# The state buffer of a chunked scan: chunk index outermost, channel groups innermost

## What was changed

The state buffer keeps its place, size and type. Its index order goes from (real or imaginary, group, lane, chunk) to (real or imaginary, chunk, lane, group). In the scan, one step's elements of a lane were 4 bytes wide and 792 bytes apart from group to group (132 bytes from lane to lane); they become runs of 32 groups next to each other, and of 96 elements where three lanes go together. The scan's small tiles `zz`, `q12` and `a8` are turned in the same way. The copies in and out of the buffer ran along the chunks, 4 bytes apart; they now step by 768 bytes from chunk to chunk. The rows of the final states come out in another order, which the host's unpacking follows. VectorE also waits once for its own instructions before the first fill.

```diff
-        self.zz = sb("zz", [128, 2, 32, 3], F32)
-        self.q12 = sb("q12", [128, 2, 2, 32, 3], F32)
-        self.a8 = sb("a8", [128, 2, 2, 32, 3], F32)
+        self.zz = sb("zz", [128, 2, 3, 32], F32)
+        self.q12 = sb("q12", [128, 2, 2, 3, 32], F32)
+        self.a8 = sb("a8", [128, 2, 2, 3, 32], F32)
...
-        self.Xp = X[:, 0:25344].bitcast(F32).rearrange("p (r g l k) -> p r g l k", r=2, g=32, l=6)
-        self.Xq = X[:, 0:25344].bitcast(F32).rearrange("p (r a k) -> p r a k", r=2, k=33)
+        self.Xp = X[:, 0:25344].bitcast(F32).rearrange("p (r k l g) -> p r k l g", r=2, k=33, l=6)
+        self.Xq = X[:, 0:25344].bitcast(F32).rearrange("p (r k a) -> p r k a", r=2, k=33)
+        self.Xe = X[:, 0:25344].bitcast(F32).rearrange("p (r k l g) -> p r g l k", r=2, k=33, l=6)
...
-                copy(K.Xq[0:64, ri, 6 * g0:6 * g0 + 12, 1:33], K.bank(2 * pair + ri)[0:64, 0:384].rearrange("q (a k) -> q a k", k=32),
+                copy(K.Xe[0:64, ri, g0:g0 + 2, :, 1:33], K.bank(2 * pair + ri)[0:64, 0:384].rearrange("q (g l k) -> q g l k", g=2, l=6),
...
-            copy(K.Sb[blk % 2][0:64, ri].rearrange("q g (l k) -> q (g l) k", k=32), K.Xq[0:64, ri, 24 * blk:24 * blk + 24, 0:32], "SbF", h, blk)
+            copy(K.Sb6[blk % 2][0:64, ri], K.Xe[0:64, ri, 4 * blk:4 * blk + 4, :, 0:32], "SbF", h, blk)
...
-                e.tensor_copy(out=K.Xp[64:128, ri, g0:g0 + 2, 0:2, 1:33], in_=p[:, :, 0:2, ::-1]).then_inc(*q.up())
-                e.tensor_copy(out=K.Xp[64:128, ri, g0:g0 + 2, 2:6, 1:33], in_=p[:, :, 5:1:-1, ::-1]).then_inc(*q.up("XB", h, blk, pair, ri))
+                e.tensor_copy(out=K.Xe[64:128, ri, g0:g0 + 2, 0:2, 1:33], in_=p[:, :, 0:2, ::-1]).then_inc(*q.up())
+                e.tensor_copy(out=K.Xe[64:128, ri, g0:g0 + 2, 2:6, 1:33], in_=p[:, :, 5:1:-1, ::-1]).then_inc(*q.up("XB", h, blk, pair, ri))
...
             for k in range(32):
-                e.tensor_tensor(out=zz, in0=K.Xp[:, :, :, ls, k], in1=K.Xp[:, :, :, ls, k + 1], op=ALU.add).then_inc(*q.up())
+                e.tensor_tensor(out=zz, in0=K.Xp[:, :, k, ls, :], in1=K.Xp[:, :, k + 1, ls, :], op=ALU.add).then_inc(*q.up())
                 q.wait_own()
-                e.tensor_tensor(out=K.q12[:, :, :, :, 0:nl], in0=K.a8[:, :, :, :, 0:nl], in1=zz2, op=ALU.mult).then_inc(*q.up())
+                e.tensor_tensor(out=K.q12[:, :, :, 0:nl, :], in0=K.a8[:, :, :, 0:nl, :], in1=zz2, op=ALU.mult).then_inc(*q.up())
                 q.wait_own()
-                e.tensor_tensor(out=K.Xp[:, :, :, ls, k + 1], in0=K.q12[:, 0, :, :, 0:nl], in1=K.q12[:, 1, ::-1, :, 0:nl], op=ALU.add).then_inc(*q.up())
+                e.tensor_tensor(out=K.Xp[:, :, k + 1, ls, :], in0=K.q12[:, 0, :, 0:nl, :], in1=K.q12[:, 1, ::-1, 0:nl, :], op=ALU.add).then_inc(*q.up())
                 q.wait_own()
...
-            e.tensor_copy(out=K.Sb6[blk % 2][64:128, ri, :, 0:2, ::-1], in_=K.Xp[64:128, ri, gs, 0:2, 0:32]).then_inc(*q.up())
-            e.tensor_copy(out=K.Sb6[blk % 2][64:128, ri, :, 5:1:-1, ::-1], in_=K.Xp[64:128, ri, gs, 2:6, 0:32]).then_inc(*q.up("SbB", h, blk))
+            e.tensor_copy(out=K.Sb6[blk % 2][64:128, ri, :, 0:2, ::-1], in_=K.Xe[64:128, ri, gs, 0:2, 0:32]).then_inc(*q.up())
+            e.tensor_copy(out=K.Sb6[blk % 2][64:128, ri, :, 5:1:-1, ::-1], in_=K.Xe[64:128, ri, gs, 2:6, 0:32]).then_inc(*q.up("SbB", h, blk))
...
+    q.wait_own()
     for blk in range(8):
         xb(0, blk)
     scan(0)
```

More of the change, by code:

```diff
@@ L490, in fin_t @@
                 take(b)
-                e.transpose(K.bank(b)[0:96, 0:128], K.Xq[:, ri, 96 * tr:96 * tr + 96, 32], K.identf[:]).then_inc(*q.up("finT", h, i))
+                e.transpose(K.bank(b)[0:96, 0:128], K.Xq[:, ri, 32, 96 * tr:96 * tr + 96], K.identf[:]).then_inc(*q.up("finT", h, i))
                 frees[b] = [("fo", h, i)]
@@ L1316, in xb @@
                 p = K.bank(2 * pair + ri)[64:128, 0:384].rearrange("q (g l k) -> q g l k", g=2, l=6)
-                e.tensor_copy(out=K.Xp[64:128, ri, g0:g0 + 2, 0:2, 1:33], in_=p[:, :, 0:2, ::-1]).then_inc(*q.up())
-                e.tensor_copy(out=K.Xp[64:128, ri, g0:g0 + 2, 2:6, 1:33], in_=p[:, :, 5:1:-1, ::-1]).then_inc(*q.up("XB", h, blk, pair, ri))
+                e.tensor_copy(out=K.Xe[64:128, ri, g0:g0 + 2, 0:2, 1:33], in_=p[:, :, 0:2, ::-1]).then_inc(*q.up())
+                e.tensor_copy(out=K.Xe[64:128, ri, g0:g0 + 2, 2:6, 1:33], in_=p[:, :, 5:1:-1, ::-1]).then_inc(*q.up("XB", h, blk, pair, ri))
     def scan(h):
         g0 = 32 * h
-        e.tensor_copy(out=K.a8[:, 0], in_=K.A8[:, 0, g0:g0 + 32].unsqueeze(1).unsqueeze(3).to_broadcast([128, 2, 32, 3])).then_inc(*q.up())
-        e.tensor_copy(out=K.a8[:, 1, 0], in_=K.A8[:, 1, g0:g0 + 32].unsqueeze(2).to_broadcast([128, 32, 3])).then_inc(*q.up())
+        e.tensor_copy(out=K.a8[:, 0], in_=K.A8[:, 0, g0:g0 + 32].unsqueeze(1).unsqueeze(1).to_broadcast([128, 2, 3, 32])).then_inc(*q.up())
+        e.tensor_copy(out=K.a8[:, 1, 0], in_=K.A8[:, 1, g0:g0 + 32].unsqueeze(1).to_broadcast([128, 3, 32])).then_inc(*q.up())
         q.wait_own()
@@ L1327, in scan @@
             q.wait_ge("SbF", 0, 7)
-        e.memset(K.Xp[:, :, :, 0:2, 0], 0.0).then_inc(*q.up())
-        e.tensor_copy(out=K.Xp[:, :, :, 2, 0], in_=K.h0[:, :, g0:g0 + 32]).then_inc(*q.up())
+        e.memset(K.Xp[:, :, 0, 0:2, :], 0.0).then_inc(*q.up())
+        e.tensor_copy(out=K.Xp[:, :, 0, 2, :], in_=K.h0[:, :, g0:g0 + 32]).then_inc(*q.up())
         for blk in range(8):
@@ L1337, in scan @@
             if s:
-                e.tensor_scalar_mul(out=K.Xp[:, :, :, l0, 0], in0=K.Xp[:, :, :, l0 - 1, 32], scalar1=K.keep[:, 0:1]).then_inc(*q.up())
+                e.tensor_scalar_mul(out=K.Xp[:, :, 0, l0, :], in0=K.Xp[:, :, 32, l0 - 1, :], scalar1=K.keep[:, 0:1]).then_inc(*q.up())
                 q.wait_own()
-            zz = K.zz[:, :, :, 0:nl]
-            zz2 = zz.unsqueeze(1).to_broadcast([128, 2, 2, 32, nl])
+            zz = K.zz[:, :, 0:nl, :]
+            zz2 = zz.unsqueeze(1).to_broadcast([128, 2, 2, nl, 32])
             for k in range(32):
-                e.tensor_tensor(out=zz, in0=K.Xp[:, :, :, ls, k], in1=K.Xp[:, :, :, ls, k + 1], op=ALU.add).then_inc(*q.up())
+                e.tensor_tensor(out=zz, in0=K.Xp[:, :, k, ls, :], in1=K.Xp[:, :, k + 1, ls, :], op=ALU.add).then_inc(*q.up())
                 q.wait_own()
-                e.tensor_tensor(out=K.q12[:, :, :, :, 0:nl], in0=K.a8[:, :, :, :, 0:nl], in1=zz2, op=ALU.mult).then_inc(*q.up())
+                e.tensor_tensor(out=K.q12[:, :, :, 0:nl, :], in0=K.a8[:, :, :, 0:nl, :], in1=zz2, op=ALU.mult).then_inc(*q.up())
                 q.wait_own()
-                e.tensor_tensor(out=K.Xp[:, :, :, ls, k + 1], in0=K.q12[:, 0, :, :, 0:nl], in1=K.q12[:, 1, ::-1, :, 0:nl], op=ALU.add).then_inc(*q.up())
+                e.tensor_tensor(out=K.Xp[:, :, k + 1, ls, :], in0=K.q12[:, 0, :, 0:nl, :], in1=K.q12[:, 1, ::-1, 0:nl, :], op=ALU.add).then_inc(*q.up())
                 q.wait_own()
@@ L2112, in gather @@
             dst[seqs[-1]][POS2] = a[1280:1536]
-        fo = np.asarray(r["fout"], np.float32).reshape(2, 2, 2, 16, 6, 2, 64)
-        fo = fo.transpose(1, 4, 5, 0, 2, 3, 6).reshape(2, 6, 2, 64, 64)
+        fo = np.asarray(r["fout"], np.float32).reshape(2, 2, 2, 3, 32, 2, 64)
+        fo = fo.transpose(1, 2, 3, 5, 0, 4, 6).reshape(2, 6, 2, 64, 64)
         for s, fwd, bwd in lanes:
```

## What the kernel has to compute

```
for d in range(2):                      # forward and backward
    xr = einsum('blgn,gpn->blgp', u, bbr);  xi = einsum('blgn,gpn->blgp', u, bbi)
    # h[t] = a * h[t-1] + x[t], complex, a diagonal; h0 enters at the first token
    _, _, hr, hi = associative_scan(combine, (ar, ai, xr, xi), reverse=(d == 1), axis=1)
    y += einsum('blgp,gnp->blgn', hr, c_re[d]) - einsum('blgp,gnp->blgn', hi, c_im[d])
    final states: hr, hi at the last token of the direction
```

## The kernel as it stood

| | us |
|---|---|
| median of 3 runs | 2235.66 (2224.58 to 2246.36) |
| profiled execution | 2234.65, span of its slowest core 2233.1 |
| spans of the cores | 2215.4 to 2233.1, granted TensorE clock 0.812 to 0.820 |
| busy in the span | PE 1513.3, VectorE (DVE) 1201.5, ScalarE (ACT) 803.1, GpSimd 84.0 |
| fill of the first half, 483.50 to 505.40 | 21.90; DVE busy 18.74, ACT 13.40, PE 15.40 |
| first scan, 505.40 to 683.50 | 178.10; DVE busy 135.77, PE 82.73 |
| second scan, 726.00 to 904.00 | 178.00; DVE busy 135.73, PE 38.73 |
| drain of the second half, 904.00 to 945.00 | 41.00; ACT busy 25.89, PE 23.16, DVE 11.01 |

### One profiled run, no edit

The page is one execution under the profiler, slowest core; times in us unless marked ns, Lnnn a source line. Parts: engine busy times, 40 slices in busy tenths (PEclk is TensorE's granted clock), DMA queues, the critical chain, the costliest instruction groups (busy, mean ns, idle before and its releaser), DMA issues.

```text
span 2233.1 us, 27669 instructions; the slowest of 8 cores (2215.4 to 2233.1 us)
## 1 busy us (share of the span) xinstructions
PE 1513.3 (68%) x8668; PEld 797.8 (36%) x8668; DVE 1201.5 (54%) x2478; ACT 803.1 (36%) x1615; POOL 84.0 (4%) x126
## 2 busy tenths in 40 slices
PE   0078877759505600476777777777929999999986
PEld 0044443324204300334544444443414444444432
DVE  1764557657777877355665555564861232111168
ACT  1622222233106200437777666772333331111111
POOL 0000000003000000100000000000000000000000
PEclk9989888969857855687567667667969999999988
DMA  9352253349303100367122122112361110332243
GB/s 164 102 109 59 55 111 116 108 138 193 100 0 90 57 0 0 82 140 119 32 44 50 34 45 44 36 39 67 113 144 20 31 27 20 57 57 39 39 140 123
DMA packets 81184, 164.32 MB, mean 74 GB/s; under 512 B 37448, under 2 KB 43336, under 8 KB 74384
## 3 DMA queue, kind: packets, MB, share of 16 engines
q0 software_dynamic: 23568, 61.82, 18.0%
q1 hardware_dynamic: 57472, 100.73, 14.3%
HBM read 169.37 MB, written 51.79 MB: 99 GB/s over the span
## 4 chain that ended last, share of the span: by engine, by line
PE 42%; DVE 32%; issue 11%; ACT 7%; DMA 6%; DVEq 1%; SPq 0%; ACTq 0%; POOL 0%; POOLq 0%
PE m_ps L706 7%; DVE m_q L1345 5%; DVE m_zz L1343 4%; DVE m_X L1347 4%; PE m_ps L621 4%; PE m_ps L695 4%; PE m_ps L541 3%; DVE m_X L1138 3%; PE m_ps L525 3%; PE m_ps L658 3%; ACT m_Y L752 2%; PE m_ps L542 2%; DVE m_stats L1096 2%; ACT m_X L943 2%; PE m_ps L467 2%
## 5 line engine op out<-in xcount | busy, mean ns | idle before, releaser
L752 ACT ACTIVATE m_Y<-m_ps 128x512 bf16<-128x512 f32 (+3 forms) x368 | 204.2, 571 | 344.2 <-PE m_ps L321 94.6
L1393 DVE TENSOR_REDUCE m_nmx<-m_ps 128x1 f32<-128x1280 f32 (+1 forms) x192 | 217.5, 1134 | 158.8 <-PE m_ps L525 94.2
L943 ACT ACTIVATE m_X<-m_ps,m_nmx 128x1280 bf16<-128x1280 f32 (+1 forms) x192 | 199.6, 1040 | 13.3 <-DVE m_nmx L1393 11.9
L541 PE MATMUL m_ps<-m_identb,m_X 128*128 128x128 bf16 x704 | 134.5, 270 | 84.0 <-DVE m_dg L1407 32.3
L706 PE MATMUL m_ps<-m_X,m_wr 128*128 128x512 bf16 x768 | 175.2, 381 | 2.5 <-DMA m_X<-m_U 2.5
L491 PE MATMUL m_ps<-m_identf,m_X 128*96 128x128 f32 x8 | 2.6, 424 | 230.9 <-DVE m_X L1347 230.3
L525 PE MATMUL m_ps<-m_X 68*128 68x512 bf16 (+1 forms) x384 | 131.0, 466 | 38.5 <-ACT m_X L943 35.5
L1525 DVE SCALAR_TENSOR_TENSOR m_Y<-m_ps,m_bfno,m_X 128x512 bf16<-128x512 f32 x48 | 36.1, 751 | 216.5 <-PE m_ps L706 216.5
L542 PE MATMUL m_ps<-m_dg,m_X 128*128 128x128 bf16 x704 | 139.4, 277 | 0.0
L752 ACT ACTIVATE m_X<-m_ps 128x128 f32<-128x128 f32 (+3 forms) x216 | 86.3, 429 | 134.8 <-PE m_ps L467 37.5
L541 PEld LDWEIGHTS m_ps<-m_identb,m_X 128*128 128x128 bf16 x704 | 84.9, 123 | 132.8 <-issue 132.8
(11 more groups left out here) (184 smaller groups left out, 2637.8 us busy)
## 6 DMA issues: line engine op xcount, KB each, us to landing
m_wr<-wmod POOLq DMA_DIRECT2D x12, 1024.0 KB, 18.7
m_wr<-win_e POOLq DMA_DIRECT2D x12, 1024.0 KB, 12.7
m_X<-xin SPq DMA_DIRECT2D x24, 512.0 KB, 4.9
m_wr<-win_o POOLq DMA_DIRECT2D x8, 1024.0 KB, 16.5
m_wr<-wfno POOLq DMA_DIRECT2D x8, 1024.0 KB, 10.5
nk<-m_X SPq DMA_DIRECT2D x24, 256.0 KB, 2.2
nv<-m_Y SPq DMA_DIRECT2D x24, 256.0 KB, 3.0
zs<-m_Y SPq DMA_DIRECT2D x16, 384.0 KB, 2.3
```

Of the source, the lines that this page charges most:

```text
L541: e.matmul(po, lhsT=K.Pm[i % 2][0][:, ks], rhs=K.identb[:], start=True, stop=False)
L752: e.activation(out=out, in_=in_, func=AF.Copy, scale=scale).then_inc(*q.up(*label))
L943: e.activation(out=K.Pm[i % 2][m][:, 0:n], in_=K.bank(3 * m, 3)[:, 0:n], func=AF.Exp, bias=K.nmx[:, c:c + 1], scale=1.0, accum_out=K.Z[:, ...
L1393: e.reduce_max(out=K.nmx[:, c:c + 1], in_=K.bank(3 * m, 3)[:, 0:256 if kind else 1280], axis=AX.X, negate=True).then_inc(*q.up("nm", i, m))
```

## Measured

The edit saved 0.83% of the run time.

The changed kernel takes 2219.35 us (median) against 2237.07 us: ratio 0.9917, 95% interval 0.9894 to 0.9939, some 18 us faster. Some executions of either kernel fall into a slower state, with a lower granted clock on one half of the chip; the medians are of all executions, the ratios of the others alone. The profiled execution took 2224.06 us, the span of its slowest core 2222.5 us.

The account below looks back on a forecast made before the run. VectorE was taken to set the time in the two dependent scan chains, with ScalarE nearly full in the block loop between. 46 us gained against 15 to 40 lost: likeliest net 12 us off, 2224 us, range 2188 to 2260.

Parts of the forecast that it names:

- within 1%: Whole kernel: time changes by no more than 1% either way; chance 0.37.
- faster by over 1%: Whole kernel: the change makes it more than 1% faster; chance 0.38.
- The mechanism: Scans gain 46 us from contiguous access; copies stepping by 768 bytes lose 15 to 40 us.
- the fill: Before the first scan: copies into the state buffer, now stepped, lose about 8 us.
- the drain: After the second scan: copies out of the state buffer, now stepped, lose about 6 us.
- The scans: Both scans: contiguous additions take about 222 and 355 ns, saving about 23 us per scan, gaps staying.
- Its one row: Scan estimate's basis: a contiguous float32 tensor_tensor of 512 elements takes 686 ns.
- The block loop: Between the scans: 32 evictions and 16 copies, 0.35 and 0.7 us longer, add some 22 us to full ScalarE.
- The slower ending: Loop, fill and drain lose about 70 us, kernel near 2260 us; slower by over 1% had chance 0.25.
- the 32-byte step: ScalarE writing 64 elements: 317 ns stepped against 258 contiguous, about 0.9 ns more an element, used to price copies.

## Afterwards

### Why the prediction was right

**The forecast.** It was 2224 us, 12 us under the kernel before, with "within 1%" and "faster by over 1%" about equally likely; the kernel took 2219.35 us, ratio 0.9917. The main cause of the outcome: turning the buffer, and the scan's small tiles with it, takes 48.5 us out of the two scans, and the copies that now step by 768 bytes give 31 us of it back, on ScalarE above all. With all copies made contiguous again and the scan left in the new order, the kernel ran 44 us faster than before (ratio 0.9802), with every stage but the scans as long as before. The mechanism is the one forecast. That the time came within 5 us is in part luck, as two of the losses were off by some 6 us each, the fill too high and the drain, with the step behind it, too low.

**The scans: right in mechanism and nearly in size.** The forecast took 1.04 ns an element and a fixed 155 ns for contiguous additions, so 222 and 355 ns for 64 and 192 elements, and 23 us per scan. Its one row, 686 ns for 512 elements, could not give both figures; the changed kernel does: 225 and 358 ns, down from 272 and 518, lie 1.04 ns an element apart. The Trainium skill's page "VectorE: DVE Perf Modes", in the section on the errata for SBUF sources, gives (N+151)/0.96 ns for a float32 tensor_tensor addition; by that an estimated 224 and 357 ns, and the trace agrees. The scans fell by 24.5 and 24.0 us. The scan is a chain of dependent instructions and the next stage waits for its end, so each saved nanosecond counts: on one core VectorE's busy time in the first scan fell from 135.90 to 112.92 us and the scan from 178.3 to 153.8. The other 1.5 us is idle time between the instructions, which the forecast had left as it was.

**Which part of the change pays for the scan.** With only the scan's small tiles turned, each scan gained 4.7 us: the multiplication of 128 went from 329 to 292 ns, the additions of 64 stayed at 270 to 272 ns and those of 192 at 504. The other 19 to 20 us per scan come with the buffer's order.

**The block loop: the engine was right, the size somewhat too large.** The forecast expected 22 us on ScalarE, which was already busy for most of the loop; it was 17.3. Its copies went from 511 to 848 ns (384 elements written) and from 852 to 1487 ns (768 read), close to the 0.35 and 0.7 us more that had been forecast. But the forecast added up lengths, and neighbouring copies overlap. In the loop on one core, before:

```profile
L752 ACT ACTIVATE m_X<-m_ps 64x384 f32<-64x384 f32 x32 | 13.1, 517 | 0.0
L752 ACT ACTIVATE m_Y<-m_X 64x768 bf16<-64x768 f32 x16 | 12.7, 864 | 0.0
```

and after:

```profile
L753 ACT ACTIVATE m_Y<-m_X 64x768 bf16<-64x768 f32 x16 | 22.9, 1489 | 0.0
L753 ACT ACTIVATE m_X<-m_ps 64x384 f32<-64x384 f32 x32 | 22.3, 860 | 0.0
```

Thirty-two copies of 517 ns would make 16.5 us, and they kept the engine busy for 13.1. The two groups' busy time grew by 19.4 us, not 22; ScalarE's whole busy time in the loop grew by 18.5 us there, and the loop by 18.2. That ScalarE holds the loop is shown twice: with VectorE's copies contiguous alone the loop stayed at 55.8 us (56.1 after the change), with ScalarE's alone it fell to 46.6. It did not fall to 38.8, because VectorE, busy for 40.15 of 46.50 us there, is the next limit; the forecast named it as close behind.

**The fill: mis-sized.** Expected at 8 us, without a working of its own, it was 2.2. The forecast had VectorE's copies lengthen like ScalarE's, by 0.9 ns per element. They lengthened by 55 ns for 128 and 133 ns for 256 elements, 0.4 to 0.5 ns per element, and part of that stays hidden, since a copy starts before the one ahead of it has ended. The timeline of VectorE in the fill, before (start, length, both in us):

```profile
487.69 0.43 DVE L1318 COPY m_X<-m_ps 64x256 f32<-64x256 f32 x1
488.03 0.30 DVE L1317 COPY m_X<-m_ps 64x128 f32<-64x128 f32 x1
488.24 0.43 DVE L1318 COPY m_X<-m_ps 64x256 f32<-64x256 f32 x1
```

and after:

```profile
500.41 0.57 DVE L1319 COPY m_X<-m_ps 64x256 f32<-64x256 f32 x1
500.85 0.34 DVE L1318 COPY m_X<-m_ps 64x128 f32<-64x128 f32 x1
501.06 0.56 DVE L1319 COPY m_X<-m_ps 64x256 f32<-64x256 f32 x1
```

A pair takes 0.55 us from start to start before (487.69 to 488.24), 0.65 after (500.41 to 501.06), while the two lengths together grew by 0.18. Over 32 pairs that is some 3 us. VectorE holds the longer fill: with its copies alone stepped the fill took 25.2 us, with ScalarE's alone 23.6, with none 22.3.

**The drain: mis-sized the other way.** Expected at 6 us, again without a working, it was 9.7, and the start of the next stage slipped by another 1.8. Sixteen copies that are each 0.64 us longer make 10.2 us, and next to nothing hides them: the matmuls of a block wait for ScalarE's copy, and the activations that follow are on ScalarE too. The chain that ended last, in the drain after the change (start, length in us):

```profile
904.36 3.78 ACT m_Y L753 x3
908.14 0.96 ACT m_Y L903 x2
909.10 1.16 ACT m_Y L753
910.25 0.12 issue
910.38 1.29 ACT m_Y L753
911.75 0.62 ACT m_Y L903
912.37 0.14 issue
912.51 0.27 PE m_ps L433
```

Eight microseconds of the chain pass on ScalarE alone before a matmul is due. Over the drain on this core ScalarE's copies into the tile Y, these among them, went from 18.7% of the chain before to 49.4%. With ScalarE's copies contiguous the drain took 37.0 us, against 35.6 before and 45.3 after the change.

**The sum.** The forecast set 46 us gained against losses of 22, 8 and 6 us. These make 36, so its own net is 10 us and not the 12 it gave. The measurement is 48.5 against 31.0: 17.3 in the loop, 2.2 in the fill, 11.5 in the drain and the step behind it. The slower ending, a 768-byte step that costs copies twice what a 32-byte step does, did not come: the extra was 0.9 ns per element at 384 and 0.8 at 768 elements, against the 0.9 read from the 32-byte step. That reading was a thin one: it set copies on 64 partitions (317 ns) beside a single instruction of another function on 128 (258 ns).

**What stays open.** The granted clock in the loop fell from 0.85 to 0.67 on one core (a mean between the two levels of 1.2 and 2.4 GHz); TensorE's matmuls there took about 300 ns against 242. Ahead of the loop TensorE had stood waiting for the end of the scan in both kernels (92.1 us before, 70.1 after), and in the longer loop it was idle for 19.7 us against 12.1. The lower clock does not make the loop longer by itself: a slower TensorE could hold ScalarE only by making it wait, and ScalarE's idle time in the loop did not grow (2.7 us before, 2.4 after). This is argued; no run varied the clock alone. The step's size itself was not varied, so whether 772 bytes would cost what 768 do is not known. Orders in between, such as two groups side by side inside the chunks, were not run.

### What to carry to other kernels

A buffer that one stage fills, another walks through and a third empties has one contiguous direction to give away: price the step for every reader and writer, with counts, and look which of them are on an engine that is already full. Here a serial chain of 768 small instructions won over 288 larger copies, yet two thirds of its gain went back, most of it through the one engine with no slack left. Price copies by what each adds to the engine's busy time, and not by their lengths, where neighbours overlap. Before choosing the order for one side, see whether part of the gain can be had without touching the other: the small tiles alone gave 10 us and lengthened no copy.

### What the runs showed of the hardware

- A 768-byte step costs ScalarE alike on either side: writing 384 float32 elements went from 511 to 848 ns, reading 768 from 852 to 1487, 0.8 to 0.9 ns more per element.
- VectorE's copies differ by side. Into the buffer from PSUM the extra is 0.4 to 0.5 ns per element. Out of the buffer, as float32 to bfloat16, the slope between 256 and 512 elements went from 0.52 ns per element (291 and 424 ns) to 1.08 (438 and 714 ns): with the stepped read the copy ran at half its rate.
- Neighbouring copies on one engine overlapped: on VectorE a copy of 0.43 us was followed after 0.34 us (487.69 to 488.03), and 32 copies of 517 ns kept ScalarE busy for 13.1 us.
- A step of 12 bytes is not free either: the multiplication of 128 elements, whose operands and result all stepped by 12 bytes, took 329 ns against 292 contiguous. The Trainium skill's page "SBUF — State Buffer", section "Specifications (TRN2)", speaks of 16-byte lines that need at least two accesses each for full bandwidth; the slower steps of 12, 132, 768 and 792 bytes agree with that in kind.
